# Memory attention with probabilities scaled before they are turned, and identity transposes in four idle gaps of TensorE

## The diff under test

The exponentials are multiplied by one over their sums while the queries still lie on partitions (VectorE, 128x1024, in place, at the start of the step), and only then turned. The value product swaps its operands, so that it comes out turned (head width x queries), and ScalarE copies it from PSUM straight into omT. The four transposes of om per tile, their chunk of the turning buffers, and VectorE's 128x512 multiply are gone. A new helper, keep_busy, issues transposes of the identity matrix into psM that nobody reads: 16 ahead of the last tile's h2 transposes, 16 after the loop, 40 after the table is ready, and 50 and 24 before the pairs are summed.

```diff
@@ -124,8 +124,6 @@
             keys += [("p8", s - 2, c) for c in range(2)]
         if 0 <= s - 1 < NT:
             keys += [("h1", s - 1, c) for c in range(2)]
-        if 0 <= s - 2 < NT:
-            keys += [("o8", s - 2, 0)]
     return {k: n for n, k in enumerate(keys)}
 
 
@@ -323,8 +321,8 @@
         s_free = [sem("s_free0"), sem("s_free1")]
         qn_ready, mx_ready, p_ready = (sem(n) for n in ("qn_ready", "mx_ready", "p_ready"))
         pv_full, y_ready, rinv_ready, ri_full, spread_ready = (sem(n) for n in ("pv_full", "y_ready", "rinv_ready", "ri_full", "spread_ready"))
-        ae_full, ae_free, qm_full, qm_ready, c_full, nm8_ready, p8_ready = (sem(n) for n in (
-            "ae_full", "ae_free", "qm_full", "qm_ready", "c_full", "nm8_ready", "p8_ready"))
+        ae_full, ae_free, qm_full, qm_ready, c_full, nm8_ready, p8_ready, p8_scaled = (sem(n) for n in (
+            "ae_full", "ae_free", "qm_full", "qm_ready", "c_full", "nm8_ready", "p8_ready", "p8_scaled"))
         o8_full, om_ready, r_full, r_ready = (sem(n) for n in ("o8_full", "om_ready", "r_full", "r_ready"))
         oh_ready, before_ready, mark_ready, rank_full, count_full, g_exp_in, g_exp_out = (sem(n) for n in (
             "oh_ready", "before_ready", "mark_ready", "rank_full", "count_full", "g_exp_in", "g_exp_out"))
@@ -796,7 +794,8 @@
                     nc.scalar.mul(qm[:, :, :], four(psM[:, :]), MEM_DIM ** -0.5).then_inc(qm_ready, 1)
                 j = s - 2
                 if 0 <= j < NT:
-                    evac(("o8", j, 0), omT[:, :, :], four)
+                    actq.wait_ge(o8_full, j + 1)
+                    nc.scalar.copy(omT[:, :, :], four(psN[:, :])).then_inc(om_ready, 1)
                 j = s - 1
                 if 0 <= j < NT:
                     actq.wait_ge(nm8_ready, j + 1)
@@ -1096,16 +1095,16 @@
 
             dve.wait_ge(ld_gb1, 64)
             for s in range(NT + 4):
+                j = s - 2
+                if 0 <= j < NT:
+                    dve.wait_ge(p8_ready, j + 1)
+                    settle(V.reciprocal(rinv[:, 0, 0:4], sums_x[:, :]))
+                    by_head = prob[0][:, :].rearrange("p (h n) -> p h n", h=MEM_HEADS)
+                    V.tensor_tensor(by_head, by_head, rinv[:, 0, 0:4].unsqueeze(2).to_broadcast([P, MEM_HEADS, N_MEM]),
+                                    ALU.mult).then_inc(p8_scaled, 1)
                 if s < NT:
                     dve.wait_ge(ld_h0[s % 4], 16 * (s // 4 + 1))
                     residual(("A", s), gb1)
-                j = s - 2
-                if 0 <= j < NT:
-                    dve.wait_ge(o8_full, j + 1)
-                    settle(V.reciprocal(rinv[:, 0, 0:4], sums_x[:, :]))
-                    V.tensor_tensor(four(om[:, :]), four(psN[:, :]), rinv[:, 0, 0:4].unsqueeze(2).to_broadcast([P, 4, P]),
-                                    ALU.mult).then_inc(om_ready, 1)
-                    dve.wait_ge(om_ready, j + 1)
                 route_step(s - 4)
                 j = s - 1
                 if 0 <= j < NT:
@@ -1551,6 +1550,11 @@
                     ins = mm(out, mark[:, j % 2, k, :], oh[:, j, k, :], start=(first and k == 0), stop=(last and k == TOP_K - 1))
                 return ins
 
+            def keep_busy(n):
+
+                for i in range(n):
+                    T(psM[:, i % 4 * P:(i % 4 + 1) * P], ident[:, :], ident[:, :])
+
             for s in range(2):
                 pe.wait_ge(s_free[s], FREE_S[s])
             pe.wait_ge(y_ready, 2 * NT)
@@ -1558,6 +1562,8 @@
             for s in range(NT + 4):
                 j = s - 4
                 if 0 <= j < NT:
+                    if j == NT - 1:
+                        keep_busy(16)
                     pe.wait_ge(ln_done, LN_NO["E", j] + 1)
                     for c in range(2):
                         transposes(("h2", j, c), [hring[:, j % 4, (4 * c + i) * P:(4 * c + i + 1) * P] for i in range(4)])
@@ -1578,7 +1584,7 @@
                     ins.then_inc(r_full, 1)
                 j = s - 2
                 if 0 <= j < NT:
-                    pe.wait_ge(p8_ready, j + 1)
+                    pe.wait_ge(p8_scaled, j + 1)
                     for c in range(2):
                         transposes(("p8", j, c), [prob[0][:, (4 * c + i) * P:(4 * c + i + 1) * P] for i in range(4)])
                 if s < NT:
@@ -1598,7 +1604,7 @@
                         pe.wait_ge(r_ready, j - 1)
                     for h in range(MEM_HEADS):
                         for t in range(2):
-                            ins = mm(psN[:, h * P:(h + 1) * P], probT[0][:, 2 * h + t, :], vm[:, t, h * P:(h + 1) * P],
+                            ins = mm(psN[:, h * P:(h + 1) * P], vm[:, t, h * P:(h + 1) * P], probT[0][:, 2 * h + t, :],
                                      start=(t == 0), stop=(t == 1))
                     ins.then_inc(o8_full, 1)
                 j = s - 1
@@ -1614,10 +1620,6 @@
                             ins = mm(psM[:, h * P:(h + 1) * P], w_mq[:, k, h * P:(h + 1) * P], h1T[:, j % 2, k, :],
                                      start=(k == 0), stop=(k == KC - 1))
                     ins.then_inc(qm_full, 1)
-                j = s - 2
-                if 0 <= j < NT:
-                    pe.wait_ge(om_ready, j + 1)
-                    transposes(("o8", j, 0), [om[:, i * P:(i + 1) * P] for i in range(4)])
                 j = s - 1
                 if 0 <= j < NT:
                     pe.wait_ge(qm_ready, j + 1)
@@ -1630,16 +1632,20 @@
                 if 0 <= j < NT:
                     if j == 0:
                         pe.wait_ge(ld_wmo, 16)
-                    evacuated(("o8", j, 0))
+                    pe.wait_ge(om_ready, j + 1)
                     for c in range(2):
                         project(("E", j), c, lambda k: omT[:, k, :], lambda k, cols: w_mo[:, k, cols], MEM_HEADS)
 
+            keep_busy(16)
             pe.wait_ge(r_ready, NT)
             rank(NT - 1).then_inc(rank_full, 1)
             fill_table(NT - 2, psM[:, 0:N_EXP], True, False)
             fill_table(NT - 1, psM[:, 0:N_EXP], False, True).then_inc(table_full, 1)
             pe.wait_ge(before_ready, NT)
             mm(bank(5)[:, 0:N_EXP], ones[:, :], before[:, NT - 1, :], start=True, stop=True).then_inc(count_full, 1)
+
+            pe.wait_ge(table_ready, 1)
+            keep_busy(40)
 
             def more_items():
                 pe.wait_ge(item_cols_ready, 1)
@@ -1794,12 +1800,14 @@
                     step(r, 0)
 
             for t in range(NT):
+                if t == 0:
+                    keep_busy(50)
+                    pe.wait_ge(rows_done, 1)
+                    pe.wait_ge(gates_ready, 1)
+                    keep_busy(24)
                 pe.wait_ge(ld_pair[t], 16)
                 if t >= 2:
                     pe.wait_ge(added, t - 1)
-                elif t == 0:
-                    pe.wait_ge(rows_done, 1)
-                    pe.wait_ge(gates_ready, 1)
                 for c in range(2):
                     for k in range(TOP_K):
                         ins = mm(psS[:, t % 2, c * 512:(c + 1) * 512], gate_diag[:, TOP_K * t + k, :], pair[t][:, k, c * 512:(c + 1) * 512], start=(k == 0), stop=(k == TOP_K - 1))
```

## The program it belongs to

```python
def memory_cross_attention(h, mem, w_mq, w_mk, w_mv, w_mo):      # 4 heads of 128
    q = (h @ w_mq).reshape(B, S, MEM_HEADS, MEM_HEAD_DIM)         # S = 1024, D = 1024
    k = (mem @ w_mk).reshape(B, M, MEM_HEADS, MEM_HEAD_DIM)       # M = 256
    v = (mem @ w_mv).reshape(B, M, MEM_HEADS, MEM_HEAD_DIM)
    s = jnp.einsum('bqhd,bmhd->bhqm', q, k) * (MEM_HEAD_DIM ** -0.5)
    p = jax.nn.softmax(s, axis=-1)
    o = jnp.einsum('bhqm,bmhd->bqhd', p, v).reshape(B, S, MEM_HEADS * MEM_HEAD_DIM)
    return o @ w_mo

def reference(...):
    h = layer_norm(x)
    h = layer_norm(ALPHA * h + hybrid_mixer(h, ...))              # projection "A" (w_o) closes it
    h = layer_norm(ALPHA * h + memory_cross_attention(h, ...))    # projection "E" (w_mo) closes it
    h = layer_norm(ALPHA * h + hierarchical_moe(h, ...))          # 32 experts, top 2 of one group
    return h
```

## Baseline

| | |
|---|---|
| Median of 3 runs | 1481.34 us (1476.25 to 1484.89) |
| Profiled execution | 1481.85 us, span 1480.0 us |
| Mean granted TensorE clock | 0.93 |
| TensorE busy | 1286.2 us (87%) |
| VectorE busy | 497.4 us (34%) |
| ScalarE busy | 307.3 us (21%) |
| Steps 2 to 8 of the loop, 531 to 738 us: TensorE busy, clock | 204.98 of 207.00 us, 0.99 |
| End of the loop, 768 to 780 us: TensorE busy, clock | 10.46 of 12.00 us, 0.62 |
| Wait for the first gathered rows, 790 to 800 us | 1.97 of 10.00 us, 0.50 |
| Wait for the pairs, 1420 to 1430 us | 0.00 of 10.00 us, 0.50 |

### One profiled run, no edit

How to read it: one execution, slowest core, us unless ns; L and a number is a source line. 1 busy time by engine, 2 the same in 40 slices (tenths; PEclk the granted TensorE clock), 3 DMA queues, 4 the chain that set the end, 5 groups by cost and what they waited for, 6 DMA issues and landing times.

```text
span 1480.0 us, 21805 instructions
## 1 busy us (share of the span) xinstructions
PE 1286.2 (87%) x7660; PEld 726.3 (49%) x7661; DVE 497.4 (34%) x1006; ACT 307.3 (21%) x747; POOL 169.1 (11%) x200
## 2 busy tenths in 40 slices
PE   7999999999998999999986989989967667879845
PEld 5455557677765566666853443333323232334312
DVE  4450027656662233444562321212111101111217
ACT  1111136554451111111210101101101111111002
POOL 1140000000000000000011011101111101111006
PEclk9999999999999999999996989989988878989958
DMA  9601040000035000000365689989989999999464
GB/s 361 199 14 57 0 80 1 1 1 2 1 100 186 0 15 29 29 29 29 122 233 229 248 315 395 408 326 393 390 307 402 406 358 380 380 350 404 177 246 166
DMA packets 88599, 287.58 MB, mean 194 GB/s; under 512 B 16256, under 2 KB 18688, under 8 KB 87424
## 3 DMA queue, kind: packets, MB, share of 16 engines
q1 hardware_dynamic: 78512, 267.35, 47.7%
q0 software_dynamic: 9504, 16.80, 3.1%
q10 hardware_dynamic: 432, 1.11, 0.2%
HBM read 271.34 MB, written 29.88 MB: 204 GB/s over the span
## 4 chain that ended last, share of the span: by engine, by line
PE 81%; issue 10%; DVE 5%; DMA 2%; ACT 1%; POOL 0%; POOLq 0%; DVEq 0%; SPq 0%
PE psS L1696 13%; PE psS L1532 11%; PE psS L1368 8%; PE psS L1757 6%; PE psS L1675 6%; PE psS L1423 4%; PE psM L1614 4%; PE psT L1454 3%; PE psS L1740 3%; PE psT L1658 2%; PE psS L1688 2%; PE psT L1298 2%; PE psM L1480 2%; PE psS L1410 2%; PE psS L1317 1%
## 5 line engine op out<-in xcount | busy, mean ns | idle before, releaser
L1696 PE MATMUL psS<-w_gu,xgT 128*64 128x512 f32 x832 | 197.2, 629 | 26.7 <-issue 26.7
L1696 PEld LDWEIGHTS psS<-w_gu,xgT 128*64 128x64 f32 x832 | 61.7, 145 | 146.8 <-issue 146.8
L559 POOL TENSOR_TENSOR rstd<-var,neghalf 128x1 f32<-128x1 f32 x32 | 40.8, 1273 | 671.4 <-DVE var L894 642.3
L1532 PE MATMUL psS<-w_o,yT 128*128 128x512 f32 x256 | 113.8, 600 | 3.5 <-DMA w_o<-in_w_o 3.5
L1368 PE MATMUL psS<-hT,w_in_sb 128*128 128x512 f32 x256 | 113.8, 606 | 1.5 <-ACT hT L679 1.5
L1675 PE MATMUL psS<-w_gu,xgT 128*32 128x256 f32 x1152 | 82.3, 442 | 24.0 <-issue 24.0
L1757 PE MATMUL psS<-w_dn,actT 128*64 128x512 f32 x416 | 95.0, 598 | 0.0
L1368 PEld LDWEIGHTS psS<-hT,w_in_sb 128*128 128x128 f32 x256 | 49.5, 195 | 63.2 <-issue 61.3
L1532 PEld LDWEIGHTS psS<-w_o,yT 128*128 128x128 f32 x256 | 48.4, 193 | 60.4 <-issue 60.3
L1423 PE MATMUL psS<-kcat,qcat 128*128 128x512 f32 (+3 forms) x192 | 71.6, 499 | 0.0
L1675 PEld LDWEIGHTS psS<-w_gu,xgT 128*32 128x32 f32 x1152 | 41.8, 126 | 58.4 <-issue 42.6
(11 more groups left out here) (302 smaller groups left out, 1764.7 us busy)
## 6 DMA issues: line engine op xcount, KB each, us to landing
w_gu<-in_w_gate_up SPq DMA_DIRECT2D x66, 2048.0 KB, 21.2
w_dn<-in_w_down SPq DMA_DIRECT2D x33, 2048.0 KB, 12.9
h_scratch<-hring SPq DMA_DIRECT2D x16, 512.0 KB, 3.1
pair<-expert_rows_scratch SPq DMA_DIRECT2D x8, 1024.0 KB, 11.8
hring<-h_scratch SPq DMA_DIRECT2D x12, 512.0 KB, 3.8
hring<-in_x SPq DMA_DIRECT2D x8, 512.0 KB, 8.1
w_in_sb<-in_w_in SPq DMA_DIRECT2D x1, 2560.0 KB, 20.5
w_mk_sb<-in_w_mk SPq DMA_DIRECT2D x1, 2048.0 KB, 13.2
```

The source lines that it names most:

```text
L559: nc.gpsimd.tensor_tensor(rstd[:, n:n + 1], var[:, n:n + 1], neghalf[:, 0:1], ALU.pow).then_inc(rstd_ready, 1)
L1532: ins = mm(bank(4 + c), stationary(k), weights(k, slice(c * 512, (c + 1) * 512)), start=(k == 0), stop=(k == steps - 1))
L1696: ins = mm(bank(2 + c)[c * HALF_P:(c + 1) * HALF_P, :], xgT[s][:, k, 0:HALF_P], w_gu[w][:, k, c * 512:(c + 1) * 512], start=(k == 0), stop ...
```

## Timing with the edit

Run time went up by 0.9%.

| | kernel before | changed kernel |
|---|---|---|
| Median | 1476.67 us (8 runs, 1470.09 to 1484.89) | 1488.93 us (8 runs, 1486.35 to 1495.32) |
| Ratio to the kernel before, 95% interval | | 1.009, 1.0068 to 1.0112 |
| Profiled execution | 1481.85 us | 1488.01 us |
| Mean granted TensorE clock | 0.93 | 0.944 |

The kernel became slower by 12 us while its clock rose. The profiled execution of before is itself 5 us above its median, so the two traces show only 6 us of the 12.

A forecast was written before the change was run, and what follows sets the result against it. TensorE was taken to bound the loop in which the change acts. The terms -1.5 + 4.8 - 2.5 - 3 - 3 = -5.2 us led to a forecast of 1476 us, range 1468 to 1484.

The forecast's parts named there:

- the attention part: Memory attention ahead of the experts: -1.5 us behind the last value product, +4.8 us of waits for the new VectorE multiply.
- the gaps around the experts: TensorE clock from identity transposes: -2.5 us at router matmuls, -3 at first gate and up, -3 at the end.
- The removed transposes of the attention result: Steady part of the attention loop: TensorE waits for ScalarE's qm anyway, so removal is worth about nothing, seven times of eight.
- 1.5 us saved behind the last tile's value product: Last tile, value product to projection E: of 2.33 us ScalarE's copy keeps about 0.8, so 1.5 us go.
- Two waits for VectorE's new multiply: Steps 8 and 9: no projection A ahead of the turned probabilities, so 2.4 us lost, twice.
- Clock ahead of the experts: Identity transposes buy clock: 2.5 us for router matmuls, ranks and table, 3 us for first gate and up matmuls.
- 3 us at the end: Sums of pairs: fifteen matmuls took 9.34 us, 6.7 at full rate; VectorE waits for the first, so about 3 us saved.
- The way to a slower end: Steps 8 and 9: idle time lowers clock for query projection and E, half-clock fillers delay real work: 1490 us; slower 0.07.
- The size of the time before: Whole kernel: the starting time, itself wandering by 8 us, from which -5.2 us was taken, just inside half a per cent.

## Afterwards

### Why the prediction was wrong

The forecast was 1476 us, 1468 to 1484, from a sum of 5.2 us less than a before of 1481; the median came out at 1488.93 against 1476.67, 12 us more.

**The step that failed.** The forecast summed the attention part and the gaps around the experts and put the expert loop between them at no change, without a term. From the first to the last store of expert rows the loop took 588.08 us instead of 582.11, 6.0 us more in the two traces and about 10 by the medians (an estimate: 12.3 us less the 1.8 and 0.3 that the changed kernel takes more ahead of the loop and behind it). The two other parts of the sum were off as well. Up to the first store -2.2 us were forecast (-1.5, +4.8, -2.5 and -3) and +1.8 measured from the first scores on; for the end -3 were forecast and +0.3 measured.

**The main cause.** The 72 identity transposes ahead of the expert loop are 144 TensorE instructions. Less the 72 that the attention part saves, they move the code of the loop by 72 instructions, and the loop, whose own source is unchanged, takes longer. The changed kernel without its transposes ran as long as the kernel before (ratio 1.0003, 0.998 to 1.0025) with a loop of 574 us. With 144 semaphore increments put at its start, which bring the loop's code to the changed kernel's place and add no work to the loop, its loop took 587 us, and the changed kernel's own took 588. (In all it took 1502.05 us, as the increments themselves delay its first store by 13.5 us.) The changed kernel with all its transposes and 112 such increments, which put the loop 256 instructions behind its place in the kernel without transposes, had a loop of 577 us and came down from 1488.93 to 1480.24 us (from a ratio of 1.009 to 1.0031), though the increments delay its start by 6 us. TensorE's busy time and clock in the loop are the same (469 us and 0.90 to 0.91, without the transposes of the end) at either place; idle time is what grows, from 105 us (573.76 less 468.69) to 117 (586.62 less 469.59) when the kernel without transposes is moved. Each loop time is of one execution, and kernels at the same place differ by up to 3.4 us.

How a place costs time is shown in part. Code arrives in packets of some 16.4 KB; the slow place had 94 such packets in the loop where the fast ones had 90 and 91. In the last piece a straight run of 32 matmuls breaks after the third at the slow place and is whole at the others, with no DMA under way in the break; a packet of instructions came a microsecond ahead of it, but one comes there in every kernel. The kernel before had 95 packets and a loop of 582 us, between the two, so the count alone isn't the price. That the idle time is a wait for code is therefore argued and not shown; how long each fetch is exposed, and how it meets the weight stream, was not measured.

Point by point:

- **The removed transposes of the attention result cost nothing in the steady steps, as ScalarE's copy is waited for there anyway.** Right. From the second to the seventh scores 182.95 us pass before (529.84 to 712.79) and 183.18 after. The idle time ahead of the scores grew from 0.25 to 0.69 us where the transposes had stood.
- **1.5 us saved behind the last tile's value product, where nothing hides them.** Right: 2.33 us became 0.67.
- **Two waits for VectorE's new multiply, 2.4 us each.** Right as waits: 2.17 us, twice, for a multiply of 1.23 us. What came behind them was left out: in the last tile the turned probabilities and the value product ran at half clock, 1.97 and 3.60 us for 1.07 and 2.02, another 2.5 us. The reordered attention without any identity transpose took 4.7 us more from the first scores to the first store (341.11 against 336.41), where the waits and the saving make 3.3.
- **Clock ahead of the experts, 2.5 us for the last router matmuls and 3 us for the first gate and up.** Right in kind, too large in size. The router matmuls fell from 3.60 to 1.95 us and the first gate and up from 16.23 to 14.00 in the changed kernel. But up to the first store the transposes won 2.9 us on top of the attention part (341.11 to 338.22) and 2.4 alone (336.41 to 334.02), for 5.5 forecast. In the kernel before with the transposes added and nothing else, those ahead of the first expert ended 3.32 us too soon and its gate and up took 16.88 us.
- **3 us at the end, from clock for the first sums of pairs.** It didn't come in the changed kernel: from the last store to the end it took 59.07 us and the kernel before 58.74. Its last 24 transposes ran at full clock, took 2.84 us and ended 3.30 us before the pairs landed; the sums began with the clock down again, and VectorE started 5.5 us after the first sum instead of 6.5. The term itself was sound where the transposes reached. In the changed kernel moved by 112 instructions the same 24 ran at a granted clock of 0.63, took 4.51 us and ended 0.22 us before the pairs. VectorE then started 3.8 us after the first sum, 2.6 us sooner than before, and the end took 56.3 us. The kernel before with the transposes alone did the same (4.51 and 3.8 us, an end of 58.0). Which of the two is the usual course isn't shown, with one trace of each kernel. In the totals it doesn't stand out: the changed kernel without these 74 transposes, at 1.0062 (1.0042 to 1.0082), can't be told from the one with them, at 1.009 (1.0068 to 1.0112).
- **The way to a slower end, 1490 us,** was named as half clock for the query projection and E and fillers in the way of real work. The time is near the measured one by chance. Half clock reached the turned probabilities and the value product (the 2.5 us above), but the last projection E took 7.13 us in both kernels, the mean clock rose from 0.93 to 0.944, and the expert loop ran at the same clock.
- **The size of the time before.** The three times known then had a median of 1481.34; over eight runs it was 1476.67. A sum of -5 us on a kernel that wanders by 15 needed a wider range, or a forecast relative to a better known start. The high start made the miss look smaller: from 1476.67 the same sum gives 1471.5.

### What to carry to other kernels

Ahead of a loop with branches, count the instructions that a change adds or removes on the engine that runs it, as well as its microseconds: moving this loop by 144 instructions took 12.9 us, more than the 2.4 to 2.9 us that the transposes won back ahead of it. When a stage that the diff doesn't touch gets slower at equal busy time and clock, move its code with instructions that do nothing and see if the time follows, before looking for a cause in the data. Compare stretches from a point that both kernels reach with the same instructions: here 3.3 us of a gain of 5.7 in the first store's time were there ahead of the first edit. A fixed number of fillers runs out sooner when the clock is high: 24 lasted 2.84 us at a granted clock of 1.00 and 4.51 at 0.63, and only the slower ones reached the real work, so fillers pay only where the gap's end is known.

### What the runs showed of the hardware

- The expert loop took 574, 577, 582, 587, 588, 590 and 592 us at code shifts of -72, +184, 0, +72, +72, +72 and +144 instructions, one execution each, with the same work in it. The two fastest are the same place modulo 256, and their stores follow the same course at a distance of 2.2 to 3.8 us. That 256 is the period rests on this one pair and on the size of the packets.
- 72 semaphore increments ahead of the first transposes put these at 11.92 us where they had started at 6.1, and 60 put them at 10.08: some 0.15 us for each of the last 12, far from free. The first matmul there waited for "issue" and no longer for its data.
- Code fetches go on in the loop, one packet of some 16.4 KB about every 6 us on average (95 in 582 us), beside a weight stream at 353 GB/s.
- After 24 transposes at full clock (2.84 us for 24, 0.12 each) and 3.30 us of idle time the sums of pairs began at a granted clock of 0.57, while the idle time itself was recorded at 1.00. In this trace a 128x512 matmul is issued every 0.43 us at full clock and every 0.855 us at half. The Trainium skill, "TensorE: Matmul & The Clock Gate", section "What's actually happening", gives 2.4 and 1.2 GHz as the two levels; the ratio of the two intervals agrees.
